# Spreading norm factors with rounded single-pass products, and adding all squares on GpSimd

## The chip, the cores and the metric

One core of one Trainium2 chip. The metric is the device time of one execution of the whole program, in microseconds, as the median of several runs. Weights come from HBM in float32 and are prepared on the core; the input is one batch of 256 rows of 1024 features.

## The reference

Two transformer blocks in a row, all in float32, for x of 1 x 256 x 1024.

```python
def rms_norm(x, g):
    y = x * lax.rsqrt(jnp.mean(x * x, axis=-1, keepdims=True) + NORM_EPS)
    return y * g

# first block: 16 attention heads of three kinds, then a convolved, gated FFN
h = rmsnorm(x, attn_pre_norm);  proj = h @ w_in
mixed = concat(rmsnorm(swa), rmsnorm(fox), rmsnorm(mla))       # the latent ranks are normed too
x = x + rmsnorm(mixed @ w_out, attn_post_norm)
u = causal_depthwise_conv(rmsnorm(x, ffn_pre_norm) @ w_up);  y = (gelu(gate) * up) @ w_down
x = x + rmsnorm(y, ffn_post_norm)

# second block: layer 0 attention, layer 1 retention; each followed by a SwiGLU
for layer in range(2):
    h = rms_norm(x, gain) * (1 + scale_m) + shift_m            # from silu(c) @ ada_w
    x = x + gate_m * mixer(h)
    h = rms_norm(x, gain) * (1 + scale_f) + shift_f
    x = x + gate_f * swiglu(h)
x = rms_norm(x, final_norm)
```

In the retention mixer each of 4 heads of width 512 is normed by itself (mean and variance over its features) before it is gated.

## The kernel before

**Layout.** Activations are kept transposed: 8 tiles of 128 features (partitions) by 256 rows. A norm needs, for each row, a sum of squares over all features, that is over partitions, and then the row's factor on all 128 partitions. Both are done by TensorE.

**Weights.** The weights stream through in chunks of up to 2048 columns. ScalarE rounds a chunk to fp32r (`w_hi`, line 820), VectorE takes the rest (`w_lo = raw - w_hi`, line 2258), each in two halves, and TensorE runs three products for each block of 128 x 128 weights (`three`, lines 1506 to 1508): hi x hi, hi x lo, lo x hi. There are two split slots, so a chunk is split while the one before is used. Activations are split in the same way.

**A norm.** ScalarE squares the tiles. `sums` multiplies tiles of squares, as weights, by a column of ones, and so gets a row's sum on that row's partition (128 rows at a time, two halves r). VectorE makes the mean plus eps (line 2267), ScalarE the square root, and VectorE refines 1/sqrt in four linked steps of two columns (`refine`, lines 2282 to 2285). Then it makes two 128 x 128 diagonals, `ident` times the factor (line 2276), and `spread` multiplies them by ones in float32 (line 1618), so that the factor of row n stands in column n on every partition. A float32 product is two records in the trace.

**Additions on GpSimd.** `add_squares` (line 714) adds tiles of squares into the first one, each add waiting for the one before. `additions` says how many: 6 for four of the deferred norms, 5 for L0F, 4 for the last norm. The tiles that aren't added go through TensorE's `sums` as they are.

**Deferred norms.** Five norms (FFNPRE ahead of up, L0 ahead of qkv, L0F ahead of gu0, L1 ahead of ret_in, L1F ahead of gu1) are deferred: TensorE runs the first three chunks of the phase on activations that carry the gain but not yet the row's factor (`z`). `deferred_phase` (line 1974) hangs the sums and the spread of the norm into these chunks as hooks, counted in blocks of three products, 16 blocks to a chunk: `sums_at` in chunk 0 (in chunk 1 for FFNPRE and L0), `spread_at` in chunk 1. ScalarE copies the spread factor out of PSUM (line 1099), GpSimd multiplies the three chunks' results by it (line 765, `settle`), VectorE scales and splits the 8 tiles (lines 2582 to 2590), and from chunk 3 on TensorE uses these tiles (`h_tiles`). The order on each engine is written out by hand. On VectorE, `norm_deferred` has the two halves of the next chunk's split first, then the statistic (`rstd`), then the scaled tiles with further splits between them. For FFNPRE and L0 the residual is added just ahead, tile by tile, with the squares made right behind each tile.

**Other norms.** PRE opens the kernel; LATENT has two groups, so four columns of factors; FINAL closes the kernel and spreads its factor twice (line 1627), once for VectorE and once for ScalarE and GpSimd. The retention heads have `ret_rstd` on VectorE and `ret_spread` on TensorE (line 2209). The rows' factors of the two residual norms (`row_diag_of`, line 2347) are diagonals as well, multiplied with the rows themselves.

Of the kernel before, what the change touches and what calls it, by code (L numbers as in the profile page):

```python
# [15 lines left out]
F32 = mybir.dt.float32  # L16
F32R = mybir.dt.float32r
ACT = mybir.ActivationFunctionType
ALU = mybir.AluOpType

P = 128
# [183 lines left out]
def nth(norm):  # L205

    return sum(bool(NORM_GROUPS[i]) for i in range(norm + 1))
# [15 lines left out]
def groups_before(norm):  # L223
    return sum(len(NORM_GROUPS[i]) for i in range(norm))
# [20 lines left out]
def additions(norm, n):  # L245

    if norm == PRE:
        return 0
    if norm in DEFERRED:
        return 5 if norm == L0F else 6  # L250
    return max(n - 1 - 3, 0)
# [28 lines left out]
def build(nc, dram):  # L280
    ctx = ExitStack()
    with ctx:
        def sb(name, n, dt=F32, parts=P):
            return ctx.enter_context(nc.sbuf_tensor(name, [parts, n], dt))

        def sem(name):
            return ctx.enter_context(nc.semaphore(name))
# [13 lines left out]
        diag = sb("diag", 6 * P)  # L301
        stat, warm, row_stat = sb("stat", 32), sb("warm", 16), sb("row_stat", 32)
        mix_stat = sb("mix_stat", 64)
        busy = sb("busy", S, F32R)
        head_stat = sb("head_stat", 3 * 16)
# [42 lines left out]
        def spread_bank(i, g):  # L348
            return {LATENT: side, FFNPRE: att[1], L0: att[1]}.get(i, sco[1])[:, g * S:(g + 1) * S]
# [20 lines left out]
        diag_ready, rbc_ready, t_ready = sem("diag_ready"), sem("rbc_ready"), sem("t_ready")  # L370
# [16 lines left out]
        ret_rot, ret_s, ret_inner, v_centred, ret_o, ret_sq, ret_added, ret_ssum, ret_ms, ret_root, ret_diag, ret_rbc = (  # L387
            sem(n) for n in ("ret_rot", "ret_s", "ret_inner", "v_centred", "ret_o", "ret_sq", "ret_added", "ret_ssum", "ret_ms",
                             "ret_root", "ret_diag", "ret_rbc"))
# [229 lines left out]
        row_diag_of = lambda r: diag[:, (4 + r) * P:(5 + r) * P]  # L619
# [883 lines left out]
        def _(pe):  # L1503
# [107 lines left out]

            def spread(i):

                for g in range(len(NORM_GROUPS[i])):
                    for r in range(2):
                        pe.wait_ge(diag_ready, 2 * (groups_before(i) + g) + r + 1)
                        at = slice((2 * g + r) * P, (2 * g + r + 1) * P)
                        ins = nc.tensor.matmul(spread_bank(i, g)[:, r * P:(r + 1) * P], ones[:, 0:P], diag[:, at], start=True, stop=True)
                ins.then_inc(rbc_ready, 1)

            def norm(i, wait=8, chain=14, bank=tra[1]):

                sums(i, wait, bank, first=False)
                keep_busy(chain, bank)
                spread(i)
                for r in range(2):
                    ins = nc.tensor.matmul(tra[0][:, r * P:(r + 1) * P], ones[:, 0:P], diag[:, r * P:(r + 1) * P], start=True, stop=True)
                ins.then_inc(rbc_twin, 1)
# [220 lines left out]
            out = PH["w_out"]  # L1849
# [307 lines left out]
            swiglu_phase("gu0", L0F, 10)  # L2157
# [3 lines left out]
            deferred_phase("ret_in", L1, 8, ret_rhs, lambda c: ret_at)  # L2161
# [41 lines left out]
            def ret_spread(h):  # L2203
                if h:

                    pe.wait_ge(ret_t, h)
                for r in range(2):
                    pe.wait_ge(ret_diag, 2 * h + r + 1)
                    ins = nc.tensor.matmul(ret_rbc_of(h)[:, r * P:(r + 1) * P], ones[:, 0:P], diag[:, r * P:(r + 1) * P],
                                           start=True, stop=True)  # L2210
                ins.then_inc(ret_rbc, 1)
# [18 lines left out]
            swiglu_phase("gu1", L1F, 8)  # L2230
# [5 lines left out]
        def _(dve):  # L2236
# [24 lines left out]
            def rstd(i):  # L2261

                sizes = NORM_GROUPS[i]
                n = 2 * len(sizes)
                dve.wait_ge(ssum_ready, nth(i))
                for g, nt in enumerate(sizes):
                    ins = ts(stat[:, 2 * g:2 * g + 2], sums_bank(i)[:, 2 * g:2 * g + 2], 1.0 / (nt * P), EPS, ALU.mult, ALU.add)
                ins.then_inc(ms_ready, 1)
                refine(root_ready, nth(i), stat, n)
                if i:  # L2270

                    dve.wait_ge(rbc_ready, nth(i) - 1)
                else:
                    dve.wait_ge(ident_in, 16)
                for c in range(n):
                    ts(diag[:, c * P:(c + 1) * P], ident[:, :], stat[:, 24 + c:25 + c], -0.5, ALU.mult, ALU.mult).then_inc(diag_ready, 1)
# [111 lines left out]
            dve.wait_ge(x_in[0], 16)  # L2388

# [539 lines left out]
            def ret_rstd(h):  # L2929

                st = ret_stat[:, 32 * (h % 2):32 * (h % 2) + 32]
                dve.wait_ge(ret_ssum, h + 1)
                ts(st[:, 0:2], ssum[:, 0:2], 1.0 / RET_DV, GN_EPS, ALU.mult, ALU.add).then_inc(ret_ms, 1)
                refine(ret_root, h + 1, st, 2)

                if h:
                    dve.wait_ge(ret_rbc, h)
                else:
                    dve.wait_ge(rbc_ready, nth(L1))
                for r in range(2):  # L2940
                    ts(diag[:, r * P:(r + 1) * P], ident[:, :], st[:, 24 + r:25 + r], -0.5, ALU.mult, ALU.mult).then_inc(ret_diag, 1)
# [263 lines left out]
```

## Time and profile before

| | |
|---|---|
| median of 3 runs | 1043.69 us (1043.69 to 1044.56) |
| the profiled execution's own time | 1042.57 us |
| its span, first to last instruction | 1040.8 us |
| TensorE busy (matmul records) | 98% of the span |
| VectorE, ScalarE, GpSimd busy | 77%, 57%, 16% |
| mean granted TensorE clock | 0.996 |

A row of the timeline gives start and duration in us, engine, line, operation, the tiles out<-in, shapes, and a count where neighbours were merged; brackets give the idle time before it and who ended it. Records of TensorE overlap: a stream's pitch is the distance of starts, not the duration of one. Products whose weights and columns are float32 stand as two records each.

### The profile page before, as it was taken

Reading aid. Unit: us, or ns where it says so; the run is one execution under the profiler, and the core shown is the slowest. Engines: PE = TensorE matmul, PEld = TensorE weight load, DVE = VectorE, ACT = ScalarE, POOL = GpSimd, SP = SyncE. Lnnn points to the kernel's source line nnn. Section 1 sums busy time; section 2 is a strip of 40 time slices with the busy share of each in tenths; the row PEclk is TensorE's granted clock in tenths of the full one; section 3 lists DMA queues with packets and bytes.
Section 4 is the critical chain, followed back from the end, with each engine's and each line's share of the span. In section 5 each row is a group of like instructions: output and inputs, shape, how many; then the busy total and the mean of one; then the engine's idle time right before and its main releaser. Section 6 shows DMA issues by size and latency. Waiting matters only on the chain.

```text
span 1040.8 us, 19237 instructions
## 1 busy us (share of the span) xinstructions
PE 1024.4 (98%) x7860; PEld 974.9 (94%) x7860; DVE 804.5 (77%) x1378; ACT 592.5 (57%) x1027; POOL 165.4 (16%) x172
## 2 busy tenths in 40 slices
PE   8999999999999999999999999999999999999997
PEld 7988898999889997999999999988999999999997
DVE  5877799999997977588999788885678576674443
ACT  5688676666446766665444455443465566544443
POOL 1000134333102100032212011201100123111010
PEclk8999999999999999999999999999999999999999
DMA  9733356776894433457998787653435546774441
GB/s 364 266 117 123 122 195 243 282 285 248 342 401 146 157 126 118 188 191 275 377 370 308 288 322 271 202 196 127 163 122 186 179 142 235 280 260 148 168 168 41
DMA packets 34132, 227.49 MB, mean 219 GB/s; under 512 B 3795, under 2 KB 4092, under 8 KB 10492
## 3 DMA queue, kind: packets, MB, share of 16 engines
q1 hardware_dynamic: 33596, 223.63, 58.9%
q0 software_dynamic: 448, 2.63, 0.6%
q8 instruction: 62, 1.02, 0.4%
q14 instruction: 26, 0.21, 0.1%
HBM read 225.19 MB, written 2.63 MB: 219 GB/s over the span
## 4 chain that ended last, share of the span: by engine, by line
PE 87%; DVE 9%; ACT 2%; issue 1%; DMA 1%; POOL 0%; SPq 0%; POOLq 0%; ACTq 0%; DVEq 0%
PE psum L1506 21%; PE psum L1508 21%; PE psum L1507 21%; DVE w_lo L2258 3%; PE psum L1571 2%; PE psum L1574 2%; PE psum L1573 2%; PE psum L1922 2%; PE psum L1924 2%; PE psum L1923 2%; PE psum L1713 1%; ACT w_hi L820 1%; DVE arena L2582 1%; PE psum L1868 1%; PE psum L1605 1%
## 5 line engine op out<-in xcount | busy, mean ns | idle before, releaser
L2258 DVE TENSOR_TENSOR w_lo<-raw,w_hi 128x1024 fp32r<-128x1024 f32 (+2 forms) x340 | 387.3, 1160 | 143.5 <-ACT w_hi L820 137.8
L820 ACT ACTIVATE w_hi<-raw 128x1024 fp32r<-128x1024 f32 (+2 forms) x340 | 333.4, 996 | 210.3 <-PE psum L1508 155.7
L1506 PE MATMUL psum<-h_hi,w_hi 128*128 128x256 f32 (+1 forms) x1144 | 324.3, 283 | 5.1 <-DVE w_lo L2258 2.6
L1508 PE MATMUL psum<-h_hi,w_lo 128*128 128x256 f32 (+1 forms) x1144 | 320.1, 280 | 0.0
L1507 PE MATMUL psum<-h_lo,w_hi 128*128 128x256 f32 (+1 forms) x1144 | 319.9, 280 | 0.0
L1506 PE MATMUL psum<-hid_hi,w_hi 128*128 128x256 f32 (+1 forms) x952 | 270.9, 285 | 0.5 <-DVE w_lo L2258 0.4
L1507 PE MATMUL psum<-hid_lo,w_hi 128*128 128x256 f32 (+1 forms) x952 | 268.1, 282 | 0.0
L1508 PE MATMUL psum<-hid_hi,w_lo 128*128 128x256 f32 (+1 forms) x952 | 268.1, 282 | 0.0
L1506 PEld LDWEIGHTS psum<-h_hi,w_hi 128*128 128x128 f32 x1144 | 214.8, 188 | 8.5 <-DVE w_lo L2258 5.1
L1507 PEld LDWEIGHTS psum<-h_lo,w_hi 128*128 128x128 f32 x1144 | 215.7, 189 | 0.7 <-issue 0.7
L1508 PEld LDWEIGHTS psum<-h_hi,w_lo 128*128 128x128 f32 x1144 | 215.2, 188 | 0.0
L1506 PEld LDWEIGHTS psum<-hid_hi,w_hi 128*128 128x128 f32 x952 | 179.4, 188 | 2.0 <-DVE w_lo L2258 1.2
L1507 PEld LDWEIGHTS psum<-hid_lo,w_hi 128*128 128x128 f32 x952 | 179.5, 189 | 0.0
L1508 PEld LDWEIGHTS psum<-hid_hi,w_lo 128*128 128x128 f32 x952 | 179.3, 188 | 0.0
L2370 DVE CUSTOM_DVE_ANT_0 arena<-arena 128x1024 f32<-128x1024 f32 x96 | 127.9, 1369 | 0.6 <-DMA arena<-in_ada 0.3
L714 POOL TENSOR_TENSOR arena<-arena 128x256 f32<-128x256 f32 x33 | 28.2, 855 | 412.4 <-ACT arena L1295 255.8
L1186 ACT ACTIVATE hid_hi<-arena 128x256 fp32r<-128x256 f32 x60 | 25.1, 418 | 100.9 <-DVE arena L2645 75.1
L734 POOL TENSOR_TENSOR hid_lo<-arena,hid_hi 128x256 fp32r<-128x256 f32 x44 | 41.9, 952 | 169.2 <-ACT hid_hi L1186 157.1
L765 POOL TENSOR_TENSOR arena<-arena 128x256 f32<-128x256 f32 x30 | 36.2, 1225 | 77.6 <-ACT arena L1084 64.7
L1922 PE MATMUL psum<-w_hi,hid_hi 128*128 128x512 f32 x88 | 34.8, 396 | 0.0
L1924 PE MATMUL psum<-w_lo,hid_hi 128*128 128x512 f32 x88 | 34.7, 395 | 0.0
L1923 PE MATMUL psum<-w_hi,hid_lo 128*128 128x512 f32 x88 | 34.7, 395 | 0.0
(297 smaller groups left out, 1221.2 us busy)
## 6 DMA issues: line engine op xcount, KB each, us to landing
arena<-in_ada SPq DMA_DIRECT2D x48, 1024.0 KB, 6.6
raw<-in_gu SPq DMA_DIRECT2D x44, 1024.0 KB, 6.7
raw<-in_ret_in SPq DMA_DIRECT2D x24, 1024.0 KB, 4.9
raw<-in_up SPq DMA_DIRECT2D x22, 1024.0 KB, 4.9
raw<-in_dn SPq DMA_DIRECT2D x32, 704.0 KB, 4.2
raw<-in_qkv SPq DMA_DIRECT2D x12, 1024.0 KB, 5.0
raw<-in_down SPq DMA_DIRECT2D x11, 1024.0 KB, 7.9
raw<-in_ret_o SPq DMA_DIRECT2D x8, 1024.0 KB, 4.9
```

The source lines that it names most:

```text
L714: nc.gpsimd.tensor_tensor(acc, acc, sq[:, k * S:(k + 1) * S], ALU.add).then_inc(sq_added, 1)
L734: nc.gpsimd.tensor_tensor(hid_lo[:, cut], ff["hid"][:, S * (j % 2):S * (j % 2) + S], hid_hi[:, cut].bitcast(F32), ALU.subtract).then_inc(h ...
L765: nc.gpsimd.tensor_tensor(settled_tile(i, c, b), settled_tile(i, c, b), rbc_copy(i), ALU.mult)\
L820: nc.scalar.activation(w_hi[chunk % SPLIT_SLOTS][:, a:b], raw[chunk % RAW_SLOTS][:, a:b], ACT.Copy)\
L1506: nc.tensor.matmul(out, w[0], hc, start=start, stop=False, skip_group_check=True)
L1507: nc.tensor.matmul(out, w[0], lc, start=False, stop=False, skip_group_check=True)
L1508: return nc.tensor.matmul(out, w[1], hc, start=False, stop=stop, skip_group_check=True)
L1922: nc.tensor.matmul(bank[:, :], hid_hi[:, t:t + P], whi[:, w], start=c == 0 and k == 0, stop=False, skip_group_check=True)
L1923: nc.tensor.matmul(bank[:, :], hid_lo[:, t:t + P], whi[:, w], start=False, stop=False, skip_group_check=True)
L1924: ins = nc.tensor.matmul(bank[:, :], hid_hi[:, t:t + P], wlo[:, w], start=False, stop=last and k == 1, skip_group_check=True)
L2258: tt(w_lo[s][:, a:b], raw[chunk % RAW_SLOTS][:, a:b], w_hi[s][:, a:b].bitcast(F32), ALU.subtract)\
L2370: ins = nc.vector.tensor_tensor_reduce(w, w, cond_silu, 1.0, 0.0, ALU.mult, ALU.add, sums[:, b:b + 1])
```

## The change

The refinement gives the factor itself, with six steps instead of four: the last two round the factor to fp32r (the coarse column) and take the rest (the fine column). The diagonals of these norms go. A spread is now, for each half of the rows, two fp32r products that add up in PSUM: the coarse column, broadcast as weights, times an identity that was rounded once at the start, and the same with the fine column. This holds for PRE, LATENT, the five deferred norms, FINAL with its twin, and the retention heads; the residual norms keep their diagonals. GpSimd adds all eight tiles for the deferred norms, so one tile is left for TensorE's sums. The hooks move: gu0's sums from block 10 to 14 and its spread from 0 to 4; ret_in's and gu1's sums from 8 to 9 and their spreads from 0 to 2.

```diff
     if norm in DEFERRED:
-        return 5 if norm == L0F else 6
+        return 7
...
-        diag = sb("diag", 6 * P)
+        diag = sb("diag", 4 * P)
...
+        ident_r, factor = sb("ident_r", P, F32R), sb("factor", 8, F32R)
+        ret_factor = sb("ret_factor", 8, F32R)
...
+            def over_partitions(bank, r, of, c):
+
+                out = bank[:, r * P:(r + 1) * P]
+                nc.tensor.matmul(out, of[:, c:c + 1].to_broadcast([P, P]), ident_r[:, :], start=True, stop=False, skip_group_check=True)
+                return nc.tensor.matmul(out, of[:, c + 4:c + 5].to_broadcast([P, P]), ident_r[:, :], start=False, stop=True,
+                                        skip_group_check=True)
+
             def spread(i):
 
+                pe.wait_ge(factor_ready, nth(i))
                 for g in range(len(NORM_GROUPS[i])):
                     for r in range(2):
-                        pe.wait_ge(diag_ready, 2 * (groups_before(i) + g) + r + 1)
-                        at = slice((2 * g + r) * P, (2 * g + r + 1) * P)
-                        ins = nc.tensor.matmul(spread_bank(i, g)[:, r * P:(r + 1) * P], ones[:, 0:P], diag[:, at], start=True, stop=True)
+                        ins = over_partitions(spread_bank(i, g), r, factor, 2 * g + r)
                 ins.then_inc(rbc_ready, 1)
...
-                    ins = nc.tensor.matmul(tra[0][:, r * P:(r + 1) * P], ones[:, 0:P], diag[:, r * P:(r + 1) * P], start=True, stop=True)
+                    ins = over_partitions(tra[0], r, factor, r)
                 ins.then_inc(rbc_twin, 1)
...
-            swiglu_phase("gu0", L0F, 10)
+            swiglu_phase("gu0", L0F, 14, spread_at=4)
...
-            deferred_phase("ret_in", L1, 8, ret_rhs, lambda c: ret_at)
+            deferred_phase("ret_in", L1, 9, ret_rhs, lambda c: ret_at, spread_at=2)
...
+                pe.wait_ge(ret_factors, h + 1)
                 for r in range(2):
-                    pe.wait_ge(ret_diag, 2 * h + r + 1)
-                    ins = nc.tensor.matmul(ret_rbc_of(h)[:, r * P:(r + 1) * P], ones[:, 0:P], diag[:, r * P:(r + 1) * P],
-                                           start=True, stop=True)
+                    ins = over_partitions(ret_rbc_of(h), r, ret_factor, 2 * (h % 2) + r)
...
-            swiglu_phase("gu1", L1F, 8)
+            swiglu_phase("gu1", L1F, 9, spread_at=2)
...
-                refine(root_ready, nth(i), stat, n)
-                if i:
-
+                if nth(i) > 1:
                     dve.wait_ge(rbc_ready, nth(i) - 1)
-                else:
-                    dve.wait_ge(ident_in, 16)
-                for c in range(n):
-                    ts(diag[:, c * P:(c + 1) * P], ident[:, :], stat[:, 24 + c:25 + c], -0.5, ALU.mult, ALU.mult).then_inc(diag_ready, 1)
+                refine_rounded(root_ready, nth(i), stat, n, factor, 0, factor_ready)
+
+            def refine_rounded(ready, count, st, n, to, c, done):
+
+                m, r, a, f = st[:, 0:n], st[:, 12:12 + n], st[:, 18:18 + n], st[:, 24:24 + n]
+                dve.wait_ge(ready, count)
+                link(nc.vector.reciprocal(r, st[:, 6:6 + n]))
+                link(stt(a, r, -0.5, m, ALU.mult, ALU.mult))
+                link(tt(a, a, r, ALU.mult))
+                link(stt(f, a, 1.5, r, ALU.add, ALU.mult))
+                link(nc.vector.tensor_copy(to[:, c:c + n], f))
+                tt(to[:, c + 4:c + 4 + n], f, to[:, c:c + n].bitcast(F32), ALU.subtract).then_inc(done, 1)
...
             dve.wait_ge(x_in[0], 16)
+            dve.wait_ge(ident_in, 16)
+            nc.vector.tensor_copy(ident_r[:, :], ident[:, :])
```

`ret_rstd` changes in the same way, with its own columns for even and odd heads.

## Rows read from the trace of the kernel before

**Rows 1.** The page, part 1: busy us (share of the span) and instructions.

```profile
PE 1024.4 (98%) x7860; PEld 974.9 (94%) x7860; DVE 804.5 (77%) x1378; ACT 592.5 (57%) x1027; POOL 165.4 (16%) x172
```

**Rows 2.** Who waited for whom: us in total, times, longest.

```profile
ACT arena L1099 <- PE psum L1618: 9.3, 5, 2.4
...
PE psum L1506 <- DVE w_lo L2258: 3.0, 6, 1.0
```

**Rows 3.** Groups of TensorE instructions by line: busy us, mean ns, idle before.

```profile
L1605 PE MATMUL psum<-ones,arena 128*128 128x1 f32 x88 | 10.9, 246 | 0.3 <-DVE arena L2387 0.2
...
L1618 PE MATMUL psum<-diag,ones 128*128 128x128 f32 x36 | 6.0, 298 | 0.8 <-DVE diag L2276 0.8
...
L2209 PE MATMUL psum<-diag,ones 128*128 128x128 f32 x16 | 2.5, 280 | 0.5 <-DVE arena L2953 0.5
```

**Rows 4.** Timeline of TensorE at the norm ahead of up: start, duration.

```profile
133.68 0.95 PE L1605 MATMUL psum<-ones,arena 128*128 128x1 f32 x8
134.49 0.37 PE L1506 MATMUL psum<-hid_hi,w_hi 128*128 128x256 f32 x1
...
137.09 0.61 PE L1618 MATMUL psum<-diag,ones 128*128 128x128 f32 x4
137.45 0.36 PE L1506 MATMUL psum<-hid_hi,w_hi 128*128 128x256 f32 x1
```

**Rows 5.** Timeline of GpSimd and VectorE at the same norm.

```profile
126.53 5.22 POOL L714 TENSOR_TENSOR arena<-arena 128x256 f32<-128x256 f32 x6 [96.04 <-ACT arena L826]
...
131.95 2.35 DVE L2258 TENSOR_TENSOR w_lo<-raw,w_hi 128x1024 fp32r<-128x1024 f32 x2
134.66 0.16 DVE L2267 TENSOR_SCALAR stat<-psum 128x2 f32<-128x2 f32 x1 [0.36 <-PE psum L1605]
135.09 0.17 DVE L2282 RECIPROCAL stat<-stat 128x2 f32<-128x2 f32 x1 [0.27 <-ACT stat L836]
...
135.89 0.49 DVE L2276 TENSOR_SCALAR diag<-ident,stat 128x128 f32<-128x128 f32 x2
```

**Rows 6.** Timeline at the norm ahead of gu0, and the last wait behind it.

```profile
447.69 0.62 ACT L1295 ACTIVATE arena<-x 128x512 f32<-128x512 f32 x1
...
448.22 2.36 DVE L2258 TENSOR_TENSOR w_lo<-raw,w_hi 128x1024 fp32r<-128x1024 f32 x2
...
449.01 1.40 PE L1605 MATMUL psum<-ones,arena 128*128 128x1 f32 x12
...
452.51 0.61 PE L1618 MATMUL psum<-diag,ones 128*128 128x128 f32 x4
...
489.74 0.36 PE L1506 MATMUL psum<-h_hi,w_hi 128*128 128x256 f32 x1 [1.19 <-DVE arena L2645]
```

**Rows 7.** One line of GpSimd (ns min/median/max), and two collisions with VectorE.

```profile
L714 POOL TENSOR_TENSOR arena<-arena x33: 733/759/1259, 126.5 to 1015.2; 128x256 f32<-128x256 f32 x33
...
461.40 3.18 POOL L765 TENSOR_TENSOR arena<-arena 128x256 f32<-128x256 f32 x1 [2.69 <-ACT arena L1084]
...
461.64 2.35 DVE L2258 TENSOR_TENSOR w_lo<-raw,w_hi 128x1024 fp32r<-128x1024 f32 x2
...
478.22 1.25 DVE L2370 CUSTOM_DVE_ANT_0 arena<-arena 128x1024 f32<-128x1024 f32 x1
...
478.83 1.24 POOL L734 TENSOR_TENSOR hid_lo<-arena,hid_hi 128x256 fp32r<-128x256 f32 x1 [0.44 <-ACT hid_hi L1186]
...
479.40 1.75 DVE L2370 CUSTOM_DVE_ANT_0 arena<-arena 128x1024 f32<-128x1024 f32 x1
```

**Rows 8.** Timeline at the norm ahead of gu1.

```profile
842.48 0.40 ACT L1295 ACTIVATE arena<-x 128x256 f32<-128x256 f32 x1
...
843.01 2.35 DVE L2258 TENSOR_TENSOR w_lo<-raw,w_hi 128x1024 fp32r<-128x1024 f32 x2
```

**Rows 9.** Timeline of TensorE: the first and the last norm's spread.

```profile
12.21 1.22 PE L1618 MATMUL psum<-diag,ones 128*128 128x128 f32 x4 [0.80 <-DVE diag L2276]
...
1034.42 0.71 PE L1618 MATMUL psum<-diag,ones 128*128 128x128 f32 x4
```

More of the change, by code:

```diff
@@ L369, in build @@
         ms_ready, root_ready = sem("ms_ready"), sem("root_ready")
-        diag_ready, rbc_ready, t_ready = sem("diag_ready"), sem("rbc_ready"), sem("t_ready")
+        factor_ready, rbc_ready, t_ready = sem("factor_ready"), sem("rbc_ready"), sem("t_ready")
         hh_ready, h_tiles, x_tiles = sem("hh_ready"), sem("h_tiles"), sem("x_tiles")
@@ L386, in build @@
             "conv_in", "conv_tap", "gelu_ready", "hid_ready", "hid_hh", "hid_tiles"))
-        ret_rot, ret_s, ret_inner, v_centred, ret_o, ret_sq, ret_added, ret_ssum, ret_ms, ret_root, ret_diag, ret_rbc = (
+        ret_rot, ret_s, ret_inner, v_centred, ret_o, ret_sq, ret_added, ret_ssum, ret_ms, ret_root, ret_factors, ret_rbc = (
             sem(n) for n in ("ret_rot", "ret_s", "ret_inner", "v_centred", "ret_o", "ret_sq", "ret_added", "ret_ssum", "ret_ms",
-                             "ret_root", "ret_diag", "ret_rbc"))
+                             "ret_root", "ret_factors", "ret_rbc"))
         ret_t, ret_y, ret_hh, ret_tiles, ret_first = (sem(n) for n in ("ret_t", "ret_y", "ret_hh", "ret_tiles", "ret_first"))
@@ L617, in turned_rows @@
             return (tra + att)[k // 2][:, k % 2 * S:k % 2 * S + S]
-        row_diag_of = lambda r: diag[:, (4 + r) * P:(5 + r) * P]
+        row_diag_of = lambda r: diag[:, r * P:(r + 1) * P]
         def rotated(r):
@@ L2933, in ret_rstd @@
                 ts(st[:, 0:2], ssum[:, 0:2], 1.0 / RET_DV, GN_EPS, ALU.mult, ALU.add).then_inc(ret_ms, 1)
[L2934 to L2941, printed above, removed]
+                if h >= 2:
+                    dve.wait_ge(ret_rbc, h - 1)
+                refine_rounded(ret_root, h + 1, st, 2, ret_factor, 2 * (h % 2), ret_factors)
             def ret_scale(h):
```

## The prediction

> **What bounds the kernel now.** The page first: TensorE is busy 98% of the span [rows 1], so a TensorE instruction that goes is worth its pitch, unless TensorE then arrives earlier at something that is late anyway. The list of waits says where that is: TensorE waits little, but nearly all of it for weight splits (L2258), and for banks that VectorE frees, as at 489.74 [rows 6], and ScalarE waits 9.3 us in five pieces for the spread products of the five deferred norms (L1618 to L1099) [rows 2]. So around each deferred norm there are two tracks: TensorE's products of the next phase, which run on raw activations, and the chain sums, VectorE, spread, ScalarE, VectorE, which catches up with them some chunks later. A saving on the first counts only if the second isn't later. The grouped lines give the number of products [rows 3]; the timeline around one norm gives their prices.
>
> **The change part by part.** *Sums.* Four of the deferred norms send two tiles of squares through TensorE (8 records each), the one ahead of gu0 three (12); all will send one (4 records). Eight records move the next product from 133.68 to 134.49 [rows 4]: 0.10 each. So 24 of the 88 records go, 2.4 us of TensorE: 0.4 at four places, 0.8 at gu0.
>
> *Spread.* Each half-row product of two records (float32, diagonal times ones) becomes two single-record products, so the number of records stays and only the pitch can change. Four take 137.09 to 137.45, 0.09 each, and the product behind them lasts 0.36 [rows 4]. No row has a rounded product of 128 columns. Below, it is half the pitch of the 256-column products: 134.49 to 137.09 holds 21 of them, 0.12 each [rows 4], so 0.06; above, that pitch itself, 0.12. Four then cost 0.24 to 0.48 against 0.36, plus or minus the 0.08 of the longer product behind. The one-column products at 0.10 show that a weight load alone takes nearly that long, so I take the upper middle: 0.05 to 0.1 saved per spread. The Trainium skill (TensorE: Matmul & The Clock Gate, Back-to-back issue gap) gives some 81 ns for 128 columns in a stream with weight loads and 56 ns for a product by itself; by the second figure a spread would give 0.15, by the first next to nothing, and the row with one column stands by the first.
>
> *VectorE.* From reciprocal to the first diagonal are four linked steps, 135.09 to 135.89, 0.20 each; two diagonals end at 136.38 [rows 5]. New: five linked steps and a last one of 0.16, at 136.25. The first product starts 0.08 later than with the first diagonal (136.17), the second 0.13 earlier than with the second. The rounded identity is copied while VectorE is idle for the first weights; the identity is among the first transfers; I price it at nothing (0.3 if it lands after them).
>
> *GpSimd.* This is the part with a price. An add of the chain takes about 0.75 [rows 7], with 0.14 to the next: six take 5.22 [rows 5]. One more (two at gu0) comes behind the last square, and just there VectorE starts the two weight splits of the next chunk. The two engines hold each other up. At 478.83 an add that begins inside a VectorE instruction lasts 1.24, gets in when that one ends, and the next VectorE instruction needs 1.75 where the one before needed 1.25 [rows 7]. At 461.40 one lasts 3.18, until both splits that began at 461.64 are through [rows 7]. So a blocked add costs GpSimd the rest of a split or of both, and a split behind an add costs VectorE 0.5. The Trainium skill (SBUF — State Buffer, Who interferes with whom) calls it an exclusive lock on a port pair that whoever starts first keeps for a whole instruction. The first case agrees; the second doesn't, since the add began 0.24 before the splits and lost to both.
>
> **Place by place.** *Start (PRE).* The four records last until 12.21 + 1.22 = 13.43, twice as long as elsewhere [rows 9]; VectorE waits for them. Start 0.08 later, each shorter by up to half: -0.3 (-0.6 to +0.1).
>
> *Latent norm* (eight records) and four *retention heads* (sixteen [rows 3]): six spreads at 0.1: -0.6 together (-1.5 to 0).
>
> *Norms ahead of up and qkv* (same pattern twice). The sixth add ends at 131.75, the seventh would begin at 131.90, the split at 131.95 [rows 5]. If the add is first, the splits move 0.5, TensorE waits 0.5 for the first, sums end 0.2 to 0.3 later and the statistic of 134.66 is 0.1 to 0.25 late. If the split is first, the add gets in between the two, the sums wait 0.1, the second split moves 0.5 and the statistic is 0.1 late. The refinement gives 0.13 back. The saved 0.4 is eaten in both: +0.05 each, +0.1 together. Bounds each: -0.45 if nothing collides (the 0.36 that VectorE waits at 134.66 goes too), +0.8 if the add is behind both splits.
>
> *Norm ahead of gu0.* The squares of tiles 6 and 7 come in one ScalarE instruction, done at 448.31; the first split began at 448.22 [rows 6]. So add 6, at 448.39, starts inside it, gets in at about 449.3, ends at 450.0 and pushes the second split to 451.1; add 7 gets in at 451.0 and ends at 451.7. TensorE reaches the sums, four blocks of three products later than at 449.01, at 449.01 + 4 x 0.355 = 450.4. It stands idle 1.3 us. The four records end at 452.3, the statistic is at 452.4, the factors are out 1.6 later at 454.0 (before: from 134.66 to 136.25 by the new steps), and TensorE, 0.5 + 6 x 0.355 behind the sums, spreads at 454.3 instead of 452.51 [rows 6]. From there ScalarE's copy, the scaled tiles, the splits and the first products of gu0 follow each other without TensorE until it waits for a bank, as before at 489.74 [rows 6]. So the end of that wait moves by what the spread moves: +1.8. The cover that hid the adds so far was the older order, in which tiles 6 and 7 never went through GpSimd. Bounds: +0.45 if both adds are unhindered (4 blocks later, 0.8 fewer records, so spread at 453.0), +2.2 if they are behind both splits.
>
> *Norm ahead of ret_in.* TensorE saves 0.4; the spread is three blocks further from its start, so about 0.2 later than now; the next late split catches TensorE. Net 0 (-0.4 to +0.5).
>
> *Norm ahead of gu1.* The last square ends at 842.88, so the add begins at 842.96 and the split at 843.01 [rows 8]. I take the add to be in time (done at 843.7, sums wanted at about 844.0); the splits end 0.5 later, the spread about 0.2; the early chunks of gu1 have hardly slack: +0.1 (-0.4 to +2.1).
>
> *End (FINAL).* The adds don't change. The first four records lasted 0.71 because the second diagonal was late [rows 9]; new ones start 0.1 later and end 0.1 earlier, the twin's too: -0.2 (-0.4 to +0.1).
>
> **Sum.** -0.3 - 0.6 + 0.1 + 1.8 + 0.0 + 0.1 - 0.2 = +0.9 on the profiled execution's 1042.57. The shown median is 1.12 above that execution, 1043.69; with it 1044.6.
>
> **Rivals.** *GpSimd slips in everywhere.* The lock is short or the order favours it. For it: the median of the 33 adds is 0.76, though VectorE works beside them [rows 7]. Against: the two collisions. Then up and qkv give -0.45 each, gu0 +0.45, the rest as above less 0.3: -1.8, 1041.9; with the low ends of the spread prices -2.7, 1041.0.
>
> *The add ahead of gu1 loses (slower).* Place: 842.96 against 843.01 [rows 8]. If VectorE has the port first and keeps it for both splits as at 461.64, the add runs from 845.2 to 845.95, TensorE stands from 844.0 on for 2 us, the spread is 2.2 late and so are the weights of the chunks behind: +2 instead of +0.1, in all +2.8, 1046.5. It decides from a wait over 1 us on; with add 7 merely between the splits it is +0.9 and the total +1.7. For it: the add at 461.40 was earlier by more and lost. Against: at 478.83 the add got in after one instruction.
>
> *The products aren't single-pass.* Then each spread has eight records, four more at 0.09: 2.2 for the six on TensorE's own track, 0.7 for the two at the end, 0.9 at the start, where records take twice as long: +3.8 in place of -1.1, in all +5.8, 1049.5. Against: all weight products are of rounded operands and run as one record each.
>
> **Chances.** Forecast 0.48; slips in 0.27; gu1 loses 0.22; not single-pass 0.03. What a measurement can tell from no change is 0.2%, 2.1 us: 1041.6 to 1045.8. Of the second case half is beyond it (0.13, and 0.01 of the forecast); of the forecast 0.07 is above it, of the third 0.2, and the fourth: 0.30 slower. Same: 0.56. The range takes the second case's centre and the third's: 1041.5 to 1047.0; the forecast's own is 1043.5 to 1045.8.
>
> **What would show it.** L1605 with 64 records; spreads with one record each way at 0.06 to 0.12; an L714 chain of seven at each deferred norm, at gu0 with adds of over 1 us and a second split of over 1.5 us; a TensorE wait of about 1.3 us for GpSimd's add ahead of gu0's sums, and none at gu1. Wrong if TensorE never waits for GpSimd, or if the waits in gu0's first chunks end no later relative to its start than now.

## The result and the profile after

The changed kernel takes 1047.57 us (median of 6 runs, 1047.30 to 1051.43) against 1043.69 for the kernel before on the same chip: ratio 1.0045, interval 1.0031 to 1.0059. The forecast was 1044.6, its range 1041.5 to 1047.0. The profiled execution took 1047.30, span 1045.5, so 4.73 more than that of before.

The page's part 1, the list of waits of PE, which is TensorE (for whom: us in total, times, longest) and the grouped lines of the products that changed, all of after:

```profile
PE 1026.5 (98%) x7836; PEld 976.4 (93%) x7836; DVE 805.3 (77%) x1377; ACT 592.2 (57%) x1027; POOL 171.5 (16%) x178
```

```profile
PE psum L1508 <- DVE w_lo L2265: 5.0, 9, 1.2
...
PE psum L1607 <- POOL arena L716: 1.3, 1, 1.3
```

```profile
L1607 PE MATMUL psum<-ones,arena 128*128 128x1 f32 x64 | 8.0, 242 | 1.8 <-POOL arena L716 1.3 <-DVE arena L2400 0.4
...
L1618 PE MATMUL psum<-ident_r,factor 128*128 128x128 f32 x20 | 5.2, 289 | 0.0
...
L1617 PE MATMUL psum<-ident_r,factor 128*128 128x128 f32 x20 | 5.0, 279 | 0.1
```

Against [rows 1] TensorE has 24 instructions less and is busy 2.1 us longer. The sums have the 64 records forecast (88 in [rows 3]), a spread product is one record, and there is the one wait of 1.3 us for GpSimd. The split waits of line 1508 went from 6 to 9 pieces, 3.0 to 5.0 us [rows 2]. These waits don't add up to 4.7 us, and the granted clock is 0.996 in both.

Where it went is read from the starts of the same weight product in the two traces. The names are those of the phases: up, gu0 and gu1 are the first projections of the three feed-forward parts, dn0 and dn1 the second projections of the two SwiGLUs, and ret_o is the output projection of the retention. From chunk 3 on of up, gu0 and gu1 TensorE multiplies weights with the tiles of `h`, in dn0, dn1 and ret_o with those of `hid`. Length of each stretch in us (the last two columns are the two kernels with three extra products of experiment 7):

| stretch | forecast of its change | before | after | before + 3 products | after + 3 products |
|---|---|---|---|---|---|
| first product at | -0.3 | 15.07 | 14.69 | 16.10 | 15.00 |
| to the norm ahead of up | part of -0.6 | 103.37 | 103.34 | 103.28 | 103.26 |
| that norm, first chunks of up | +0.05 | 44.79 | 44.56 | 44.78 | 44.85 |
| rest of up | 0 | 93.20 | 95.02 | 93.35 | 93.34 |
| norm ahead of qkv and around | +0.05 | 112.04 | 111.99 | 112.12 | 112.06 |
| norm ahead of gu0 | +1.8 | 50.06 | 52.00 | 50.05 | 51.98 |
| rest of gu0, dn0 | 0 | 136.08 | 136.08 | 136.21 | 136.26 |
| norm ahead of ret_in | 0 | 30.55 | 29.69 | 30.55 | 29.69 |
| heads 0 and 1 | part of -0.6 | 93.69 | 93.66 | 93.71 | 93.66 |
| norm ahead of gu1 | +0.1 | 35.76 | 35.80 | 35.75 | 35.78 |
| rest of gu1 | 0 | 96.13 | 97.92 | 96.26 | 96.52 |
| dn1 | 0 | 54.59 | 55.20 | 54.59 | 54.59 |
| end, to the execution's time | -0.2 | 18.92 | 19.08 | 18.92 | 19.00 |

(Left out are 158 us, in which no column differs by more than 0.1; heads 2 and 3 are in there, 0.05 shorter after.) gu0's norm is the forecast. What was not forecast, beside the 0.86 less ahead of ret_in, is 4.2 us in up, gu1 and dn1, at places that the change doesn't touch. The view of windows shows it: each row is a window in us, its length, PE's busy time, the number of matmul records that touch it, the granted clock, the DMA share and GB/s. First of before, then of after (up, gu0, gu1, dn1):

```profile
190.00:250.00 60.00, 60.00 (x512) 1.00 0.75 278
505.00:565.00 60.00, 60.00 (x512) 1.00 0.96 363
890.00:950.00 60.00, 60.00 (x512) 1.00 0.67 248
985.00:1015.00 30.00, 30.00 (x256) 1.00 0.49 169
```

```profile
190.00:250.00 60.00, 60.00 (x502) 1.00 0.71 271
505.00:565.00 60.00, 60.00 (x512) 1.00 0.99 376
890.00:950.00 60.00, 60.00 (x503) 1.00 0.68 252
985.00:1015.00 30.00, 30.00 (x252) 1.00 0.56 185
```

PE is busy all the time in every row, with a granted clock of 1.00 and no wait, and yet runs 502 products in a window instead of 512. By the starts a triple of products (the three of one block) takes 353.3 ns in the one case (a pitch of 117.8 ns a product) and 360.0 in the other (120.0); in dn1 356.0 (118.7) against 360.0. Over 700 products of up, 800 of gu1 and 480 of dn1 this makes 1.6, 1.8 and 0.6 us. The pitch holds for a whole stretch, and it changes at a stall. In gu1 of after, that is here:

```profile
872.40 0.28 PE L1510 MATMUL psum<-h_hi,w_lo 128*128 128x256 f32 x1
872.87 0.38 PE L1508 MATMUL psum<-h_hi,w_hi 128*128 128x256 f32 x1 [0.19 <-DVE w_lo L2265]
...
874.39 0.29 PE L1508 MATMUL psum<-h_hi,w_hi 128*128 128x256 f32 x1
874.51 0.28 PE L1509 MATMUL psum<-h_lo,w_hi 128*128 128x256 f32 x1
874.63 0.28 PE L1510 MATMUL psum<-h_hi,w_lo 128*128 128x256 f32 x1
874.75 0.29 PE L1508 MATMUL psum<-h_hi,w_hi 128*128 128x256 f32 x1
```

Up to 872.40 the pitch is 117.8. Then a split is late, the next product starts 0.47 behind the last (0.35 more than the pitch), and some ten products on the triples take 0.36 us each: so until the end of dn1, 1300 products later. Before has no stall in gu1 from the norm on.

### The profile page after: what moved, and what is told of

Read it like the earlier page. It is cut to its first block, busy times and chain, and to the rows that moved or that the text cites. A ratio compares the mean times of both kernels' runs of the same rounds, so it can differ in the third digit from the quotient of the medians.

```text
span 1045.5 us, 19194 instructions
## 1 busy us (share of the span) xinstructions
PE 1026.5 (98%) x7836; PEld 976.4 (93%) x7836; DVE 805.3 (77%) x1377; ACT 592.2 (57%) x1027; POOL 171.5 (16%) x178
## 3 DMA queue, kind: packets, MB, share of 16 engines
q8 instruction: 62, 1.02, 0.4%
## 4 chain that ended last, share of the span: by engine, by line
PE 83%; DVE 11%; ACT 4%; issue 1%; POOL 1%; DMA 0%; POOLq 0%; SPq 0%; DVEq 0%; ACTq 0%
PE psum L1508 20%; PE psum L1509 20%; PE psum L1510 20%; DVE w_lo L2265 4%; PE psum L1573 2%; PE psum L1576 2%; PE psum L1575 2%; PE psum L1930 2%; PE psum L1932 2%; PE psum L1931 2%; ACT w_hi L822 2%; DVE arena L2597 1%; PE psum L1721 1%; DVE h_lo L2605 1%; PE psum L1876 1%
## 5 line engine op out<-in xcount | busy, mean ns | idle before, releaser
L1508 PE MATMUL psum<-h_hi,w_hi 128*128 128x256 f32 (+1 forms) x1144 | 328.1, 287 | 5.8 <-DVE w_lo L2265 3.2
L716 POOL TENSOR_TENSOR arena<-arena 128x256 f32<-128x256 f32 x39 | 34.3, 880 | 417.9 <-ACT arena L1297 262.4
L767 POOL TENSOR_TENSOR arena<-arena 128x256 f32<-128x256 f32 x30 | 37.0, 1253 | 66.1 <-ACT arena L1086 54.9
```

The lines of the kernel that those rows point to most:

```text
L716: nc.gpsimd.tensor_tensor(acc, acc, sq[:, k * S:(k + 1) * S], ALU.add).then_inc(sq_added, 1)
L767: nc.gpsimd.tensor_tensor(settled_tile(i, c, b), settled_tile(i, c, b), rbc_copy(i), ALU.mult)\
L1508: nc.tensor.matmul(out, w[0], hc, start=start, stop=False, skip_group_check=True)
```

## Experiments

The times of the kernel before are from the same chip, run beside each. "At the fast pitch" means: the profiled time less what its triples at 360.0 took over 353.3 (356.0 in the hid phases); it is good to some 0.2 us.

**1. The spread part alone.**

```diff
-        return 7
+        return 5 if norm == L0F else 6
-            swiglu_phase("gu0", L0F, 14, spread_at=4)
+            swiglu_phase("gu0", L0F, 10)
```

(ret_in's and gu1's hooks likewise.)

> The spread part alone (refinement, rounded identity, two rounded products per half row); GpSimd's additions and the hooks are those of before. Theory A: what the trace of after shows beyond the forecast is a second pitch of TensorE's products, 120.0 ns instead of 117.8 with no wait between them, which is picked anew at every stall and kept until the next; it belongs to no part of the change. Then the spread itself gives -0.3 (start) -0.6 (latent, heads) -0.2 (end) = -1.1 us against before, and each of the stretches up, gu0, gu1 and dn1 may run at either pitch, in another mix than in before or after; with all of them as in before 1042.5 to 1043, with up slow +1.6, with gu1 and dn1 slow +2.5. Rival B: the rounded products, or the tensors that they move in SBUF, leave TensorE slow; then up, gu1 and dn1 are at 120.0 as in after, gu0 is at 117.8, and the time is about 3 us over before (-1.1 + 4.1).

Measured: 1045.12 (10 runs, 1043.34 to 1047.53) against 1043.47, ratio 1.0018 (1.0006 to 1.0029). Up and gu1 at 117.8, gu0, dn0 and ret_o at 120.0: neither the mix of before nor of after. Rival B falls. At the fast pitch 1041.4.

**2. The additions and hooks alone**, on the kernel before: the same lines the other way round.

> GpSimd's seventh and eighth tile and the moved hooks alone; spreads are the diagonals times ones of before. My forecast's term: TensorE waits about 1.3 us for GpSimd ahead of gu0's sums and everything behind is 1.8 to 1.9 us late, other norms about 0. Theory A: the pitch of up, gu1 and dn1 is drawn by the stalls ahead of them and need not be that of after. Rival C: the slow pitch comes with the additions (their changed stalls ahead of up and in gu1), so up, gu1 and dn1 are slow here as in after and spread_only has none: +1.9 + 4.1 = 6 us over before. Rival B: none slow, +1.9.

Measured: 1048.30 (1045.08 to 1050.12), ratio 1.0043 (1.0032 to 1.0055). gu0's norm takes 52.04, up is at 117.8, gu0 and dn0 at 120.0, gu1 and dn1 at 120.0 behind the same stall as in after. At the fast pitch 1043.7. Rival C is right for gu1 and wrong for up.

**3. After with gu0's place undone.**

```diff
-        return 7
+        return 5 if norm == L0F else 7
-            swiglu_phase("gu0", L0F, 14, spread_at=4)
+            swiglu_phase("gu0", L0F, 10)
```

> After with one place undone: ahead of gu0 GpSimd adds five tiles as before, three go through TensorE, hooks at 10 and 0. If my forecast's term is right and alone, TensorE's wait of 1.3 us for GpSimd goes and the first products at gu0's full speed come 1.8 to 1.9 us earlier: 1047.4 - 1.9 = 1045.5 with the pitches of after. Theory A: the stretches behind gu0 (gu1, dn1) may change pitch although nothing of them is touched: then up to 2.5 us less, 1043.0. Rivals B and C: gu1 and dn1 stay at 120.0.

Measured: 1044.95 (1042.93 to 1046.62), ratio 1.0012 (1.0003 to 1.0022). gu0's norm is back at 50.03 and the wait for GpSimd is gone: this step of the prediction is shown. Pitches as in after.

**4. Drains.** TensorE waits for its own last product.

```diff
+                if ph.name in DRAIN and j in DRAIN[ph.name]:
+                    pe.wait_ge(half_done, 2 * (ph.chunk0 + j))
```

> After, and TensorE waits for the end of its own last product (no other engine) at the start of chunks 8, 10, 12, 14, 16, 18 of up and gu1, 8, 11, 14, 17 of gu0, 3, 6 of dn0 and 1, 3, 5, 7 of dn1: 22 short stalls in stretches that now run without one. Theory A: after each stall the pitch is drawn anew, so 117.8 and 120.0 ns stand behind one another within a phase; at least one change in up, gu1 or dn1. Theory A': a stall of this one kind always leads to the same pitch, in all phases alike. Rivals B and C: the pitch hangs on the phase (its code, addresses, or what VectorE and GpSimd do), so up, gu1 and dn1 stay at 120.0 and gu0 at 117.8 throughout. Cost of the drains themselves: 22 times 0.1 to 0.3 us.

Measured: 1058.32 (one run). Behind each drain in up, gu0 and gu1 the pitch is 120.0, 16 of 16, also where it was 117.8 before it; in dn0 and dn1 118.7, 6 of 6. gu0 so ran at 120.0 and most of dn1 at 118.7, the reverse of after. Theory A' holds within each kind of phase. The stall of 872.9 now ended in 117.8: a stall that another engine ends may go either way.

**5. Both kernels once more.**

> After, unchanged, once more. Theory A1: which pitch follows a stall is fixed by the program (the first runs of after, of after with gu0 undone and of after with drains are the same program up to gu0 and had the same pitch in the first three chunks of up, 117.8, and after the stall of chunk 7, 120.0); then up, gu1 and dn1 are at 120.0 and gu0 at 117.8 again, and the time is 1047.3 within 0.3. Theory A2: it is drawn in each execution; then at least one of up, gu0, gu1, dn1 differs, and the times lie between about 1043.2 (all at 117.8) and 1050 (all at 120.0).

> Before, unchanged, once more. Its 25 runs lie between 1042.2 and 1045.8. Theory A1: all long stretches at 117.8 (dn0 and dn1 at 118.7) again and 1042.6 within 0.3. Theory A2: a time of 1043.5 or more stands with a stretch (up 1.6, gu0 and dn0 2.3, gu1 and dn1 2.5 us) at 120.0 in the trace.

Measured: after 1047.71 (8 runs, 1044.72 to 1048.79), before beside it 1044.77 (15 runs, 1042.49 to 1046.49); before again 1045.32 (1042.59 to 1046.24). Theory A2. The windows of before, executed again, show up and gu0 slow, though it is the same program:

```profile
190.00:250.00 60.00, 60.00 (x502) 1.00 0.71 271
505.00:565.00 60.00, 60.00 (x503) 1.00 0.97 367
890.00:950.00 60.00, 60.00 (x512) 1.00 0.69 257
```

Its profiled time is 1046.13, 3.56 above the first; at the fast pitch the two are about 1042.0 and 1042.1. After: about 1043.2 and 1043.5 where the times are 1047.3 and 1048.3. So in these two pairs of traces the pitch makes nearly all of the difference.

**6. Kicks.** Drains and extra products of n columns into a bank that nobody reads, in turn.

```diff
+                for n in KICK.get(ph.name, {}).get(j, ()):
+                    if n:
+                        nc.tensor.matmul(tra[1][:, 0:n], busy[:, 0:P], busy[:, 0:n], start=True, stop=True)
+                    else:
+                        pe.wait_ge(half_done, 2 * (ph.chunk0 + j))
```

> After, with different disturbances of TensorE's stream at the start of chunks 8 to 20 of up, gu0 and gu1: the drain (wait for its own last product), which led to 120.0 in 16 of 16 chunks of up, gu0 and gu1, alternating with an extra product of 2, 64, 128, 256, 32 or 192 columns without a wait (up, gu1), or behind a drain, or two products (gu0). If the pitch is a state that the restart sets, some of these lead from 120.0 back to 117.8 and the next drain back to 120.0, the same in up and gu1. If 120.0 can only be left by a long idle time, all chunks behind the first drain stay at 120.0. Costs: each drain 0.35 us, each product 0.06 to 0.12 us: about 1047.3 + 7 to 10 us.

> After with another list of disturbances at the start of chunks 8 to 20 of up, gu0 and gu1. A drain with a 64-column product behind it led to 117.8 in both places tried; here it stands ahead of each single product, so that each of these (64, 2, 128, 32, 192, 256 columns without a wait) now meets a stream at 117.8 and not at 120.0. If what counts is the restart alone, each drain with 64 columns gives 117.8 again, whatever was before. For the single products there is no forecast of which keep 117.8; a product of 64 or 2 columns that gives 117.8 from either pitch is the cheapest reset (0.12 us against 0.52). In gu0: 64 columns three times in a row, then a drain (120.0), drain with 2 columns (117.8), 2 columns, drain (120.0), drain with 192 columns twice, and 96 columns.

Measured: 1058.53 and 1060.16 (one run each). The timeline of PE in the first, up, chunks 10 to 13 (a drain ahead of the first row; L1534 is the kick; rows 1 and 2, 4 and 5, 6 and 7, 9 and 10 stand 36 products apart):

```profile
191.11 0.28 PE L1513 MATMUL psum<-h_hi,w_lo 128*128 128x256 f32 x1
...
195.43 0.28 PE L1513 MATMUL psum<-h_hi,w_lo 128*128 128x256 f32 x1
...
195.91 0.19 PE L1534 MATMUL psum<-busy 128*128 128x64 f32 x1
...
197.32 0.28 PE L1513 MATMUL psum<-h_hi,w_lo 128*128 128x256 f32 x1
...
201.56 0.28 PE L1513 MATMUL psum<-h_hi,w_lo 128*128 128x256 f32 x1
...
203.12 0.28 PE L1511 MATMUL psum<-h_hi,w_hi 128*128 128x256 f32 x1
...
207.44 0.28 PE L1511 MATMUL psum<-h_hi,w_hi 128*128 128x256 f32 x1
...
207.80 0.22 PE L1534 MATMUL psum<-busy 128*128 128x128 f32 x1
...
208.74 0.28 PE L1512 MATMUL psum<-h_lo,w_hi 128*128 128x256 f32 x1
...
212.98 0.28 PE L1512 MATMUL psum<-h_lo,w_hi 128*128 128x256 f32 x1
```

4.32 us behind the drain is 120.0 each, 4.24 behind 64 columns 117.8, 4.32 behind the next drain, 4.24 behind 128 columns. Every kind did in gu1 what it did in up. From 120.0, products of 2, 64 and 128 columns led to 117.8, of 32, 192 and 256 not. From 117.8, those of 2, 64, 192 and 256 led to 120.0, and only 128 kept it. So a stall is not needed: every kind of disturbance tried either keeps or changes the state, by what it is and by the state that it meets, and one product of 128 columns (0.12 to 0.13 us, no wait) led to 117.8 from both.

The forecast for the drain with 64 columns behind it was missed: it doesn't give 117.8 whatever was before. From 120.0 it led to 117.8, 14 of 14, and from 117.8 to 120.0, 4 of 4. So in chunk 15 of up and gu1 the product of 32 columns met 120.0 after all, and what it does from 117.8 is not shown. And a 128-column product behind a drain, in the one place tried (gu0, chunk 13), led to 120.0. Single products stood at the same chunks in up and gu1, so kind and place are not fully told apart; for the 128 columns experiment 7 adds another chunk.

**7. Three such products**, at the start of chunk 8 of up, gu0 and gu1.

```diff
+                if ph.name in ("up", "gu0", "gu1") and j == 8:
+                    nc.tensor.matmul(tra[1][:, 0:P], busy[:, 0:P], busy[:, 0:P], start=True, stop=True)
```

> Before, and one extra product of 128 columns (no wait, into a bank that nobody reads) at the start of chunk 8 of up, gu0 and gu1. Behind such a product the pitch was 117.8 in all places tried, from 120.0 and from 117.8. The two traces of before leave 1042.1 and 1042.0 us when each triple of products at 120.0 is counted at the fast pitch. So: 117.8 behind all three, 1042.05 + 3 x 0.13 for the products + 0.3 to 0.4 for what is slow ahead of them = 1042.8, at most 0.7 more where ret_o is slow; runs within about 1 us instead of 4. Rival: the pitch is not what spreads the runs of one kernel; then they spread over 3 to 4 us as they did (1042.2 to 1046.5), around a median 0.4 higher.

> After with the same three products. Its two traces leave 1043.2 and 1043.5 us at the fast pitch. If the pitch is all that is over that, 1043.35 + 0.4 + 0.3 = 1044.0 (to 1044.7 with ret_o slow), 1.3 above the same kernel before, which is then the change's own price (forecast: 0.9). Rival: the slow pitch comes back behind the products (something in the changed kernel keeps it); then 1047.7 and 4 us above before_reset.

> The spread part alone with the same three products. Its trace leaves 1041.4 us at the fast pitch. So 1041.4 + 0.4 + 0.3 to 0.4 = 1042.2, to 1042.9 with ret_o slow: 0.6 below before_reset (forecast of the spread part: -1.1), and below the medians of before and of after. Rival: the spread part gains nothing, and it is equal to before_reset.

Measured, 12 runs each beside 29 of before (median 1044.82, 1042.34 to 1047.39):

| kernel | median us | runs | ratio to before |
|---|---|---|---|
| before + 3 products | 1043.45 | 1042.65 to 1044.97 | 0.9987 (0.9977 to 0.9997) |
| after + 3 products | 1044.39 | 1043.78 to 1045.99 | 0.9995 (0.9986 to 1.0004) |
| spread part + 3 products | 1043.34 | 1041.99 to 1045.01 | 0.9985 (0.9975 to 0.9996) |

The scatter shrinks from 5 us to between 2.2 and 3.0 (about 1 was forecast), the windows are at 511 or 512, and the medians differ by 1044.39 - 1043.45 = 0.94. That is the change's own price by the medians, and the intervals of the two ratios overlap, so its size is uncertain. The windows of after + 3 products:

```profile
190.00:250.00 60.00, 60.00 (x512) 1.00 0.74 277
505.00:565.00 60.00, 60.00 (x511) 1.00 0.96 370
890.00:950.00 60.00, 60.00 (x512) 1.00 0.67 248
```

The scatter that is left is in good part the first product's start, 15.0 to 16.1 in these three traces. There TensorE runs at two paces, whatever the kernel: the sums of the first norm, eight records in 1.02 us in the first trace of before, are thirteen in 2.91 in before + 3 products:

```profile
8.66 1.02 PE L1605 MATMUL psum<-ones,arena 128*128 128x1 f32 x8 [0.20 <-DVE arena L2387]
```

```profile
7.74 2.91 PE L1607 MATMUL psum<-ones,arena 128*128 128x1 f32 x13
```

In the sixteen traces the mean granted clock goes with it: 0.995 to 0.997 in the eleven whose first product starts at 14.64 to 15.43, 0.998 or 0.999 in the five at 15.87 to 16.19, which are of kernels with and without the change. Taken as the sign for the other runs too, it sorts them: up to 0.997 the medians are 1043.1 (6 runs) before and 1044.3 (10) after, both with the 3 products; from 0.998 on 1044.1 (6) and 1045.8 (2). At the same start the change then costs 1.2 to 1.7, and behind the first product the two traces differ by 1.4.

The spread part gains 0.1 by the medians, 0.1 to 0.3 at the same start and 0.5 behind the first product in the two traces: some of the forecast of -1.1 may be there, but no measurement here shows it clear of the scatter.

**8. After with gu1's place undone.**

```diff
-        return 7
+        return 6 if norm == L1F else 7
-            swiglu_phase("gu1", L1F, 9, spread_at=2)
+            swiglu_phase("gu1", L1F, 8)
```

> After with the place ahead of gu1 undone: six additions, hooks at 8 and 0. In both traces of after, VectorE's splits are 0.4 to 0.6 us later there, TensorE waits 0.35 us for one in chunk 4 of gu1 (at 872.9) and comes out of that wait at 120.0 ns for the 1300 products that are left. Theory: with the older place the wait is gone, TensorE goes through gu1 from its first full chunks on without a stall, at 117.8, and dn1 at 118.7, as in every trace with that place so far: 2.4 us less than after from the pitch, 0.1 from the norm: 1047.6 - 2.5 = 1045.1. Rival: the seventh addition elsewhere makes the wait; then it stays, and the pitch behind it is drawn as before: 1047.6 or 1045.1.

(Counted from 0 the chunk of that wait is 5, not 4.) Measured: 1046.91 (10 runs, 1044.27 to 1048.74), ratio 1.0021 (1.0008 to 1.0035); the profiled execution 1044.27. No stall in gu1, 117.8 and 118.7 to the end. So the place ahead of gu1 makes the stall; its seventh addition and its moved hooks were undone together, and which of the two does it is not shown. The window of gu1:

```profile
890.00:950.00 60.00, 60.00 (x512) 1.00 0.68 250
```

The median is only 0.7 to 0.8 below those of after, not 2.5 (by the ratios to before 0.5 to 2.5): the other stretches, up, gu0 and ret_o, were still free to take either pitch, and ten runs don't settle the size.

**9. The sum's other miss, and a version that uses all this.** `ret_six` is after + 3 products with six additions ahead of ret_in; the other is the spread part + 3 products with seven additions ahead of ret_in alone, hooks 9 and 2 there.

> after_reset with six instead of seven additions ahead of ret_in, its hooks left at 9 and 2: TensorE runs four more one-column records there. Theory D: the 0.86 us comes from the seventh addition (four records of 0.10 less, and a statistic that is not later); then about half of it or more goes, the stretch is 0.4 to 0.9 longer than in after_reset, 1044.8 to 1045.3. Theory E: it comes from the hooks' new places; then the stretch stays within 0.1 of after_reset, but for the four records, 0.4: the two differ in whether TensorE's wait behind the spread grows again (0.4 us at the same place in before, 0.05 in after).

> What the runs so far favour, together: the spread part, the seventh addition only ahead of ret_in (hooks 9 and 2 there), all other norms with the additions and hooks of before, and the three 128-column products. Ahead of ret_in the stretch of after was 0.86 us shorter than before in every trace with the change there, and unchanged without it; gu0 is 1.94 longer only with the change there. So, if the terms add: 0.86 below spread_reset, 1043.34 - 0.86 = 1042.5. Rival: the gain ahead of ret_in was there only because the stage before it came later; then 1043.3.

Measured: `ret_six` 1045.36 (10 runs), ret_in's norm 30.14. The records' time comes back (0.45), so theory E is right for the rest: the other 0.4 stays with the hooks. What they change shows in the timelines of GpSimd and VectorE behind ret_in's spread, first before, then after:

```profile
653.19 4.02 POOL L765 TENSOR_TENSOR arena<-arena 128x256 f32<-128x256 f32 x3 [3.06 <-ACT arena L1084]
```

```profile
653.28 3.34 DVE L2258 TENSOR_TENSOR w_lo<-raw,w_hi 128x1024 fp32r<-128x1024 f32 x2
```

```profile
656.10 4.85 POOL L767 TENSOR_TENSOR arena<-arena 128x256 f32<-128x256 f32 x3 [2.69 <-ACT arena L1086]
```

```profile
656.34 2.35 DVE L2265 TENSOR_TENSOR w_lo<-raw,w_hi 128x1024 fp32r<-128x1024 f32 x2
```

Before, GpSimd's `settle` gets in ahead of the two splits of a chunk, which take 3.34 us, and TensorE waits 0.25 us for them in chunk 3 of ret_in. After, it loses to both, the splits take 2.35, and that wait is gone, as it is in `ret_six`.

The second: 1041.92 (12 runs, 1041.30 to 1043.71) against 1044.56, ratio 0.9975 (0.9965 to 0.9985), ret_in's norm 29.68, gu0's 50.00: faster than both kernels, by 2.6 us than before and, by the ratios to before (1.0026 and 1.0045 for after), by 5 to 7 us than after. The three products alone already bring about half of the 2.6 (0.9987); the rest, some 1.2 us, lies within overlapping intervals.

## Why the prediction was wrong

The step that failed is one that the sum didn't have. It priced each norm by what TensorE, VectorE and GpSimd lose there, and put every later stretch at nothing, without a reason: each was to run at the pitch of the profiled execution of before. In its place the profiles show 4.2 us in the rest of up, in gu1 and in dn1, 2.4 of them behind a stall in gu1 that the change makes. The profiled execution of before was a lucky one: up, gu0, gu1 and dn1 were all at 117.8 (118.7), as not all of them were when it ran again (experiment 5), and the median, 1.1 above it, fits that. Point by point:

- **Norm ahead of gu0, +1.8: right**, +1.94 in after and 0 with the place undone. Timelines of GpSimd, VectorE and TensorE in after:

```profile
449.52 3.31 POOL L716 TENSOR_TENSOR arena<-arena 128x256 f32<-128x256 f32 x2 [2.17 <-ACT arena L1297]
```

```profile
449.36 2.89 DVE L2265 TENSOR_TENSOR w_lo<-raw,w_hi 128x1024 fp32r<-128x1024 f32 x2
453.59 0.16 DVE L2274 TENSOR_SCALAR stat<-psum 128x2 f32<-128x2 f32 x1 [1.34 <-PE psum L1607]
```

```profile
451.45 0.28 PE L1510 MATMUL psum<-hid_hi,w_lo 128*128 128x258 f32 x1
452.98 0.58 PE L1607 MATMUL psum<-ones,arena 128*128 128x1 f32 x4 [1.25 <-POOL arena L716]
...
455.65 0.22 PE L1617 MATMUL psum<-ident_r,factor 128*128 128x128 f32 x1
...
456.05 0.33 PE L1508 MATMUL psum<-hid_hi,w_hi 128*128 128x258 f32 x1
```

  Two adds take 3.31, the two splits 2.89 instead of 2.36 [rows 6], TensorE stands 1.25 us (1.3 forecast), and the spread is at 455.65. Less the 1.13 by which this trace runs late there, the adds end at 451.7, as forecast, and the spread is at 454.5 against 454.3.
- **Spread, 0.05 to 0.1 saved each: wrong.** Four products take 0.40 (455.65 to 456.05), 0.36 before [rows 4], and the product behind them is 0.33 long against 0.36. The lower bound, half of the 256-column pitch, was far off: 0.11 apart is nearly the whole of it. The four heads gave 0.1 instead of 0.4, the latent norm nothing, the end took 0.1. The start differs by 1.5 between executions whatever the kernel (14.64 to 16.19), so its -0.3 can't be seen.
- **Norm ahead of ret_in, 0: wrong by 0.86**, beyond its bound of -0.4. The four records count in full (0.45), and the moved hooks bring another 0.4: the next late split, which was to eat both, is not late any more, since GpSimd no longer gets in ahead of it (experiment 9).
- **Norm ahead of gu1, +0.1: right for the norm, wrong in what follows.** The add is in time, by 0.04, and the splits behind it take 2.91 instead of 2.35 [rows 8]:

```profile
845.10 0.74 POOL L716 TENSOR_TENSOR arena<-arena 128x256 f32<-128x256 f32 x1 [2.27 <-ACT arena L1297]
```

```profile
845.14 2.91 DVE L2265 TENSOR_TENSOR w_lo<-raw,w_hi 128x1024 fp32r<-128x1024 f32 x2
...
871.35 2.60 DVE L2265 TENSOR_TENSOR w_lo<-raw,w_hi 128x1024 fp32r<-128x1024 f32 x2 [1.94 <-ACT arena L1380]
```

  The norm as a whole is 0.03 to 0.04 longer. But the scaled tiles and the splits stay 0.2 us behind, as forecast for the spread. The split of 871.35 has this row before, 871.15 with the 2.13 by which after runs late there:

```profile
869.02 2.60 DVE L2258 TENSOR_TENSOR w_lo<-raw,w_hi 128x1024 fp32r<-128x1024 f32 x2 [1.94 <-ACT arena L1378]
```

  In chunk 5 TensorE loses 0.35 us at this split and comes out of the wait at 120.0. The wait is in all nine traces with the seventh addition there, and eight of them ran at 120.0 behind it; the seven without have no stall and ran at 117.8 to the end. Worth 2.4 us; the sum had nothing for it. The rival that the add would lose here leaned on the row at 461.40, read as an add that began ahead of two splits and lost to both. But VectorE was then already in another instruction, which the prediction doesn't count, so that row shows no add that came first and lost. The add here began inside a VectorE instruction too (from 844.74, 0.48 long) and yet got in ahead of the splits; what decides between the two is not shown. The row of before:

```profile
461.25 0.47 DVE L2590 SCALAR_TENSOR_TENSOR h_lo<-arena,mod,h_hi 128x256 fp32r<-128x256 f32 x1
```

- **Norm ahead of up, +0.05:** right for the norm (with 3 products: +0.07). The last wait in up, for VectorE, is in every trace, before's too, and ended in 117.8 in 6 of 16 and in 120.0 in 10: 3 and 3 with the old place ahead of up, 3 and 7 with the new. So of the 4.7 us, the 1.6 in up can't be put down to the change; whether it moves the odds, so few traces don't tell.

In all: behind the start the last two columns of the table differ by +1.4, and by +1.1 without the 0.26 that gu1's slow pitch still costs there up to the extra product. The forecast for these terms was +1.2, but it is near by luck: two misses, 0.8 too much hoped of the spreads and 0.9 too little of ret_in, cancel. By the medians the two kernels with the 3 products differ by 0.94. The medians without them differ by 2.9 and 3.9; gu1's stall (2.4 us in 8 of 9 traces, 2.1 on the mean) brings 0.94 to about 3, which is a sum of terms and no measurement of its own. What the draw in up and gu0 adds in a given set of runs stays open.

## What to carry to other kernels

In a stream without waits, count products in equal windows before and after: a time that no wait and no clock explained was a pitch here. A small late split cost not its own wait alone (0.35 us), but what TensorE did for the rest of the stretch (2.4), so a change that adds a stall ahead of a long stretch is to be priced over that stretch, and one profiled execution is to be set against the scatter of the runs first. Where two pitches exist, a cheap extra product that leads to the better one narrows the scatter, here from 5 us to 2 or 3.

## What was not expected of the hardware

Streams of 256-column products, each with its weight load, ran at two steady pitches in the same program at the same granted clock (1.00): 117.8 and 120.0 ns on h, 118.7 and 120.0 on hid. The state outlived 1300 products. What the disturbances tried did to it repeated from place to place: a wait for its own last product led to 120.0 in up, gu0 and gu1, 36 of 36 in experiments 4 and 6 together, but to 118.7 in dn0 and dn1, 6 of 6; one product of 128 columns led to 117.8, 19 of 19. Behind waits for VectorE it differed between executions of one program. What in the engine holds it, no run here shows.
